# One merged attention stage: prompt items and sample steps interleaved in one program order

### What is the reference?

```python
    s = jnp.einsum('bqhd,bqkhd->bhqk', q, kg, preferred_element_type=f32) * (HEAD_DIM_ATT ** -0.5)
    s = jnp.where(valid[:, None], s, -jnp.inf)
    p = jax.nn.softmax(s, axis=-1)
    o = jnp.einsum('bhqk,bqkhd->bqhd', p.astype(vg.dtype), vg, preferred_element_type=f32)
```

### What does the change do?

The two stages become one. `attention_order` builds two lists of steps, the prompt's and the samples', with a weight for each step, and merges them by the weight done so far, the samples' share counted at 0.8, so that they end when the prompt has a fifth left. Every engine goes through this one order and takes the steps that concern it. To fit both into memory and into the 8 banks of accumulators, buffers shrink: the chunk of keys is 256 instead of 512 (rings of 4 units of 2 pages instead of 4), the row of samples' scores `S` and the prompt's transposed weights `probT` are single instead of double, the prompt's transposes have two banks, shared with its value product and its row of factors, instead of three and one of its own, and its scores have two banks instead of four. A score in two parts of 512 keys has its maximum joined from two. The queries come tile by tile, and the cached values all on GpSimd's queue.

```diff
-class PageStream:
...
+HALF_KEYS = 2 * PAGE
+
+
+def attention_order():
+
+
+    items = [(t, hp) for t in range(NT) for hp in range(H // 2)]
+    chunks = lambda n: range(-(-(items[n][0] + 1) * P // 512))
+    prompt, sample = [], []
+
+    def scores(n):
+        return [(("score", n, c), 0.56 * min(512, (items[n][0] + 1) * P - 512 * c) / 512) for c in chunks(n)]
+
+    for n in range(2):
+        prompt += scores(n) + [(("exp", n, 0), 0.0)]
+    for n, (t, hp) in enumerate(items):
+        coming = scores(n + 2) if n + 2 < len(items) else []
+        prompt.append((("turn", n, 0), 0.22 * (t + 1)))
+        prompt += coming[0:1]
+        prompt.append((("row", n, 0), 0.2))
+        prompt.append((("value", n, 0), 0.22 * (t + 1)))
+        prompt += coming[1:]
+        if coming:
+            prompt.append((("exp", n + 2, 0), 0.0))
+    NH = PAST // HALF_KEYS
+    IT = DB // 2
+    keys = lambda i: [(("s_keys", 2 * i + b2, 0), 0.9) for b2 in range(2)] if i < IT * NH else []
+    weights = lambda it: [(("s_turn", it, g), 0.45) for g in range(NPG // 4 + 1)]
+    sample += [(("s_prep", 0, 0), 1.0)] + keys(0)
+    for it in range(IT):
+        for c in range(NH):
+            sample += keys(it * NH + c + 1) + [(("s_score", it, c), 1.1)]
+            if it:
+                sample.append((("s_value", it - 1, c), 1.0))
+        if it:
+            sample += [(("s_value", it - 1, NH), 0.3), (("s_scale", it - 1, 0), 1.0), (("s_out", it - 1, 0), 0.3)]
+        sample += [(("s_score", it, NH), 0.5), (("s_max", it, 0), 3.0), (("s_exp", it, 0), 3.0)] + weights(it)
+    for c in range(NH + 1):
+        sample.append((("s_value", IT - 1, c), 1.0))
+    sample += [(("s_scale", IT - 1, 0), 1.0), (("s_out", IT - 1, 0), 0.3)]
+    total = [sum(w for _, w in x) for x in (prompt, sample)]
+    order, at, done = [], [0, 0], [0.0, 0.0]
+    lists = prompt, sample
+    while at[0] < len(prompt) or at[1] < len(sample):
+        i = min((i for i in range(2) if at[i] < len(lists[i])), key=lambda i: done[i] / total[i] * (1.0, 0.8)[i])
+        step, w = lists[i][at[i]]
+        order.append(step)
+        at[i] += 1
+        done[i] += w
+    return items, order
...
+def stage_prompt_attention(k):
...
+    nc, a = k.nc, k.a
+    items, order = attention_order()
...
+    kT = k.view(m.take(4 * SEQ), 4, SEQ)
+    V = k.view(m.take(NT * AW), NT, AW)
+    S = k.view(m.take(LS), LS)
...
+    m = Map(k.z_at)
+    prob = [k.view(m.take(2 * SEQ), 2, SEQ) for _ in range(2)]
+    kp = [k.view(m.take(2 * AW), 2, AW) for _ in range(KV_RING)]
+    vp = [k.view(m.take(2 * AW), 2, AW) for _ in range(KV_RING)]
+    kts = [k.view(m.take(4 * HALF_KEYS), 4, HALF_KEYS) for _ in range(KV_RING)]
+    probT = k.view(m.take(2 * SEQ), 2, SEQ)
...
+    s_scores, values_out, row_out = k.psum[6][:, 0:HALF_KEYS], k.psum[turn_banks[0]][:, 0:P], k.psum[turn_banks[1]][:, 0:P]
+    s_out = k.psum[7][:, 0:2 * P]
+    parts = [(2 * P, 4 * P), (4 * P, SEQ)]
...
+    before = lambda n: group_end[n - 1] if n else 0
+
+    def load_pages(q, unit, cache, ring, sems):
+        i, b2 = divmod(unit, 2)
+        it, c = divmod(i, NH)
+        for p in range(2):
+            at = (2 * it + b2) * NPG + 2 * c + p
+            page = q.value_load(k.table[0:1, at:at + 1], min_val=0, max_val=cache.shape[1] - 1)
...
         @block.sync
         def _(sp):
...
+
+            def load_queries(t):
+                sp.dma_start(q_ring[t % 2], qv[:, :, t * P:(t + 1) * P]).then_inc(q_in[t % 2], 16)
...
+            def load_part(i):
+                lo, hi = (0, 4 * P) if i == 0 else parts[1]
...
+
+            for u in range(2):
+                load_pages(sp, u, a["cache_k"], kp, k_landed)
+            for t in (2, 3):
+                load_queries(t)
+            load_part(0)
+            for u in range(2, KV_RING):
+                load_pages(sp, u, a["cache_k"], kp, k_landed)
+            load_part(1)
+            for kind, x, y in order:
+                if kind == "s_keys" and x + KV_RING < 2 * IT * NH:
+                    sp.wait_ge(s_turned_a, uses_a[kind, x, y] + 1)
+                    sp.wait_ge(s_turned_v, uses_v[kind, x, y] + 1)
+                    load_pages(sp, x + KV_RING, a["cache_k"], kp, k_landed)
+                if kind == "score" and x >= EARLY_ITEMS:
+                    t, hp = items[x]
+                    if hp == H // 2 - 1 and y == len(widths(t)) - 1 and t + 2 < NT:
+                        sp.wait_ge(scores, score_no[x, y] + 1)
+                        load_queries(t + 2)
 
         @block.gpsimd
         def _(pool):
+            pool.memset(qblk, 0.0).then_inc(zero, 1)
             pool.memset(second[:, 0:P], 0.0).then_inc(laid, 1)
             pool.tensor_copy(second[:, P:2 * P], k.b["attn_causal"]).then_inc(laid, 1)
-            for n in range(early_values):
-                if n == 0:
-                    pool.wait_ge(made, EARLY_ITEMS)
-                k.stream.load_values(pool, n)
+            pool.wait_ge(made, EARLY_ITEMS)
+            for u in range(KV_RING):
+                load_pages(pool, u, a["cache_v"], vp, v_landed)
+            for i in range(IT * NH - 2):
+                pool.wait_ge(v_used, i + 1)
+                for u in (2 * i + KV_RING, 2 * i + KV_RING + 1):
+                    load_pages(pool, u, a["cache_v"], vp, v_landed)
 
         @block.tensor
...
+            def score(n, c):
...
+                w = widths(t)[c]
...
+                if t >= 2 and hp == 0 and c == 0:
+                    pe.wait_ge(q_in[t % 2], 16 * (t // 2))
...
+                if score_no[n, c]:
+                    pe.wait_ge(maxed, 2 * score_no[n, c])
+                for i in range(2):
+                    rows = slice(i * HD, (i + 1) * HD)
+                    last = pe.matmul(k.psum[score_banks[i]][:, 0:w], qs[rows], ks[rows, hp, c * 512:c * 512 + w], start=True, stop=True)
...
             def turn(n):
                 t, hp = items[n]
                 pe.wait_ge(exped, 2 * (n + 1))
...
-                            last = pe.transpose(k.psum[bank_of(at)][:, (j % 4) * P:(j % 4 + 1) * P], prob[n % 2][:, i, j * P:(j + 1) * P], k.c["ident"])
+                for g, w in enumerate(widths(t)):
+                    for i in range(2):
+                        if g:
+                            pe.wait_ge((kept_v, kept_a)[i], before(n) + g)
+                        elif n:
+                            pe.wait_ge((out, row_kept)[i], n)
+                        for j in range(w // P):
+                            at = g * 512 + j * P
+                            last = pe.transpose(k.psum[turn_banks[i]][:, j * P:(j + 1) * P], prob[n % 2][:, i, at:at + P], k.c["ident"])
                         last.then_inc(turned, 1)
...
+            def row(n):
                 pe.wait_ge(widened, n + 1)
-                pe.transpose(k.psum[bank_of(at)][:, 0:P], wide[n % 2], k.c["ident"]).then_inc(turned, 1)
-
-            def values(n):
+                pe.wait_ge(kept_a, group_end[n])
+                pe.transpose(row_out, wide[n % 2], k.c["ident"]).then_inc(row_turned, 1)
+
+            def value(n):
                 t, hp = items[n]
-                if n == EARLY_ITEMS:
-                    pe.wait_ge(v_in[0], 16)
-                if hp == 0 and t and t in first:
-                    pe.wait_ge(v_in[first[t]], 16)
+                if n >= EARLY_ITEMS and hp == 0:
+                    pe.wait_ge(v_in[part_of(t)], 16)
                 vs = k.early_v if n < EARLY_ITEMS else V
-                pe.wait_ge(kept_v, kept_through(n, 0))
-                pe.wait_ge(kept_a, kept_through(n, 1))
-                if n:
-                    pe.wait_ge(out, n)
+                pe.wait_ge(kept_v, group_end[n])
+                pe.wait_ge(kept_a, group_end[n])
                 for j in range(t + 1):
                     for i in range(2):
                         h = 2 * hp + i
-                        last = pe.matmul(k.psum[7][i * HD:(i + 1) * HD, 0:P], vs[:, j, h * HD:(h + 1) * HD], probT[n % 2][:, i, j * P:(j + 1) * P],
+                        last = pe.matmul(values_out[i * HD:(i + 1) * HD, :], vs[:, j, h * HD:(h + 1) * HD], probT[:, i, j * P:(j + 1) * P],
                                          start=(j == 0), stop=(j == t))
                 last.then_inc(made, 1)
...
+            def s_keys(u):
+                pe.wait_ge(k_landed[u % KV_RING], 32 * (u // KV_RING + 1))
+                for half in range(2):
+                    n = (uses_v if half else uses_a)["s_keys", u, 0]
+                    if n:
+                        pe.wait_ge(s_kept_v if half else s_kept_a, n)
+                    elif half:
+                        pe.wait_ge(prep, 2 * H + 1)
+                    for i in range(4):
+                        p, j = 2 * half + i // 2, i % 2
+                        last = pe.transpose(k.psum[s_banks[half]][:, i * PAGE:(i + 1) * PAGE], kp[u % KV_RING][:, j, p * P:(p + 1) * P], k.c["ident"])
+                    last.then_inc(s_turned_v if half else s_turned_a, 1)
+
```

(269 more changed lines are left out.)

374 lines of the change are left out of this document (76 added, 298 removed).

### Where does the old version spend its time?

One profiled execution on the slowest core, in us unless ns is written; L12 is line 12 of the kernel. 1 busy time (PEld: TensorE's weight loads), 2 busy tenths in 40 slices (PEclk: granted clock), 3 DMA queues, 4 the chain that ended last, 5 costly groups with the idle time before them and its releaser, 6 DMA issues. The chain is left out here.

```text
span 2053.3 us, 34867 instructions
## 1 busy us (share of the span) xinstructions
PE 1840.0 (90%) x13377; PEld 1591.3 (77%) x13377; DVE 1193.1 (58%) x2344; ACT 682.1 (33%) x1376; POOL 280.4 (14%) x317
## 2 busy tenths in 40 slices
PE   5999999986588986998786699999999999999997
PEld 5888899986267874566564587999999999999996
DVE  4275488999956546765342367455445544555546
ACT  5332247653523322553332244212112212111113
POOL 5414323211511002001133100000000000000000
PEclk8999999999689986999998799999999999999998
DMA  6224322111010004403899651211111111111102
GB/s 154 74 67 121 96 81 73 31 42 50 13 43 2 3 2 144 170 1 104 264 386 365 219 167 42 82 42 42 42 41 52 42 42 48 66 42 42 42 31 87
DMA packets 121985, 177.43 MB, mean 86 GB/s; under 512 B 33256, under 2 KB 73833, under 8 KB 121692
## 3 DMA queue, kind: packets, MB, share of 16 engines
q1 hardware_dynamic: 104476, 118.05, 17.7%
q0 software_dynamic: 17344, 57.16, 8.8%
HBM read 156.64 MB, written 18.01 MB: 85 GB/s over the span
## 5 line engine op out<-in xcount | busy, mean ns | idle before, releaser
L2609 PE MATMUL banks<-front_h_hi,front_w_hi 128*128 128x364 f32 (+2 forms) x744 | 256.7, 345 | 23.8 <-POOL front_w_lo L635 10.3
L2609 PE MATMUL banks<-h_hi,ml_up_hi 128*128 128x364 f32 (+1 forms) x768 | 253.7, 330 | 1.8 <-DVE h_lo L2800 1.8
L2610 PE MATMUL banks<-h_lo,ml_up_hi 128*128 128x364 f32 (+1 forms) x768 | 253.3, 330 | 0.0
L2611 PE MATMUL banks<-h_hi,ml_up_lo 128*128 128x364 f32 (+1 forms) x768 | 253.2, 330 | 0.0
L3037 DVE TENSOR_TENSOR x<-x,banks 128x512 f32<-128x512 f32 x256 | 175.7, 686 | 126.2 <-PE banks L2611 126.0
L2610 PE MATMUL banks<-front_h_lo,front_w_hi 128*128 128x364 f32 (+2 forms) x744 | 249.0, 335 | 0.0
L2611 PE MATMUL banks<-front_h_hi,front_w_lo 128*128 128x364 f32 (+2 forms) x744 | 248.6, 334 | 0.0
L2609 PE MATMUL banks<-ml_down_hi,ml_hid_hi 128*128 128x512 f32 x512 | 199.9, 390 | 2.5 <-DVE ml_hid_lo L3015 2.5
L2610 PE MATMUL banks<-ml_down_lo,ml_hid_hi 128*128 128x512 f32 x512 | 200.0, 391 | 0.0
L2611 PE MATMUL banks<-ml_down_hi,ml_hid_lo 128*128 128x512 f32 x512 | 199.9, 390 | 0.0
L299 DVE TENSOR_SCALAR_CACHE_REDUCE work<-arena,work 128x384 bf16<-128x384 f32 (+5 forms) x194 | 176.1, 957 | 1.0 <-issue 0.3
(11 more groups left out here) (457 smaller groups left out, 3332.6 us busy)
## 6 DMA issues: line engine op xcount, KB each, us to landing
upper<-in_cache_k SPq DMA_DIRECT2D x128, 256.0 KB, 6.2
upper<-in_cache_v POOLq DMA_DIRECT2D x112, 256.0 KB, 5.8
arena<-in_w_up SPq DMA_DIRECT2D x32, 512.0 KB, 4.2
arena<-in_w_down SPq DMA_DIRECT2D x32, 512.0 KB, 5.6
work<-in_w_in POOLq DMA_DIRECT2D x30, 512.0 KB, 4.6
op_raw<-in_w_out SPq DMA_DIRECT2D x24, 512.0 KB, 3.7
arena<-in_x_prompt SPq DMA_DIRECT2D x8, 512.0 KB, 5.2
upper<-in_cache_v SPq DMA_DIRECT2D x16, 256.0 KB, 5.2
```

The source lines that it names most:

```text
L2609: pe.matmul(out, lh, rh, start=start, stop=False)
L2610: pe.matmul(out, lh, rl, start=False, stop=False)
L2611: return pe.matmul(out, ll, rh, start=False, stop=stop)
```

### How fast was the old version?

| item | value |
|---|---|
| median of 3 runs | 2053.21 us |
| profiled execution: own time, span | 2055.06 us, 2053.3 us |
| granted TensorE clock, mean | 0.945 |
| TensorE busy | 1840.0 us (90%) |
| VectorE busy | 1193.1 us (58%) |
| ScalarE busy | 682.1 us (33%) |
| last product of the prompt's attention, first of the samples' (timeline) | 951.4 us, 952.08 us |

### Did it help?

Run time went up by 3.9%.

The changed kernel took 2132.51 us (median of 4 runs, 2131.27 to 2136.27) against 2054.04 us of the kernel before: ratio 1.0387, 95% interval 1.0366 to 1.0407. It is slower by 78 us, outside the range that was predicted and on the other side.

What follows compares the result with a forecast made beforehand. TensorE's products were taken to bound the merged stage at some 275 us; 32 us of uncovered items, 10 at the end and 10 on pages made 327 instead of 352 us, so 2025 us for the kernel, range 1993 to 2054.

Steps and rivals of the forecast that it cites:

- the range that was predicted: Whole kernel: 1993 to 2054 us around 2025 us; chances 0.75 faster, 0.08 within 0.3%, 0.17 slower.
- The merge was to remove TensorE's 68 idle us: Both attentions, 352 us: TensorE's 68 idle us go, so far as one stream's work covers the other's waits.
- About 1 us per item uncovered, 32 us, from the smaller buffers: Merged stage, 32 items: transposes, copies and products share two banks, leaving about 1 us each uncovered, 32 us.
- TensorE's products were a floor of 284 us, or 275 with the clock at 0.96: Merged stage: products nearly unchanged, so TensorE's 284 us are the floor, some 275 at a clock of 0.96 or above.
- Some 10 us at the end, where the prompt runs alone: End of the merged stage, with only the prompt's steps left: some 10 us added to the floor.
- Some 10 us on pages, as the transfers no longer bind on average: Start and samples' last values: some 10 us of page waits; transfers, spread over 300 us, no longer bind on average.
- 275 + 52 = 327 us: Merged stage: TensorE's 275 us plus 52 us for uncovered items, the end and pages, against 352 us before.
- The way to a slower end that I had named: In-order queues couple the streams: about 1.5 us 64 times added to 284, stage 380 us, kernel about 2080; slower 0.17.
- the expected gain: Attention stage, from 352 to 327 us: a gain of about 25 to 30 us.

### Why was the prediction wrong?

**The main cause.** The merged program order was right for TensorE and wrong for VectorE, which serves it. VectorE made each item's row of factors (0.4 us) behind the masked maxima of an item two places ahead (1.4 us), where the kernel before had made it ahead of the maxima and an item early; and TensorE, which takes its steps in order, stood 32.7 us in 26 waits for it. With this one step moved ahead on VectorE, the kernel fell from 2132.5 to 2088.5 us. ScalarE's exponentials ahead of its copies cost a further 8 us (2080.7 us with both moved; 12 us when moved alone), and the samples' last value products, put close together while their pages came a round trip at a time, 25 us (2055.3 us with these spread as well). 44, 8 and 25 us are 77 of the 78 us lost; with all three mended the ratio to the kernel before is 1.0001 (0.9987 to 1.0014).

**The merge was to remove TensorE's 68 idle us, as one stream covers the other's waits.** Right in kind. With the interleaving undone and all else kept (in turn: all steps of the prompt, then all of the samples), the changed kernel took 2276.15 us, 144 us more; with the queues mended, that is both the row and the exponentials moved, it took 2144.8 us in turn, 64 us more than interleaved (2080.7), or some 90 us more than interleaved with the last values spread.

**About 1 us per item uncovered, 32 us, from the smaller buffers.** This is the step that failed. In the stage, the prompt's weight transposes idled 36.3 us (5.1 before) and the row of factors 33.6 us, 69.9 us or 2.2 us per item. And the reason was wrong for most of it: I looked at which buffers became single, and not at what stands ahead of a step in the queue of the engine that serves it. The row's wait was one of order alone: with every buffer left as it was and this step moved, 1.8 us stayed. ScalarE's share of the transposes' waits fell from 16.7 to 0.2 us when its exponentials went behind its copies, with the same banks; but its order had been the same before the change, without such a wait, so that the order made it only together with the new arrangement of the transposes (one bank per head, the heads by turns, instead of three banks in rotation). VectorE's share, 16.0 us for its copies against 4.5 before, neither move took away (15.8 us); for this part the smaller buffers remain the likelier reason, which no run shows. The prompt alone, in turn, fell from 295 to 169 us by the two moves, against 141 before the change.

**TensorE's products were a floor of 284 us, or 275 with the clock at 0.96.** The term was mis-sized by 45 us: busy time in the stage was 320 us, as the granted clock fell to 0.85 (and by the mean clock of 0.91 in the stage before, 283.7 us come to 269 at 0.96, not 275). So far as the runs show, the waits lowered the clock: when only the row of factors was moved, 34.4 us of idle time and 11.6 us of busy time went together. It is plainest with the interleaving undone, where from 820 to 880 us the clock stayed at 0.50, its lower level of 1.2 GHz, though no wait was longer than 1.9 us:

```profile
820.00:880.00 60.00, 39.63 (x170) 21.60 (x170) 20.30 (x86) 17.06 (x59) 4.38 (x8) 0.50 0.37 126
```

In the kernel before, the same stretch had 54.32 us busy at 0.94; in turn with both steps moved it had 51.73 at 0.78. The Trainium skill, TensorE: Matmul & The Clock Gate, section "A second HAM failure mode: psum-queue depth-cycling", tells of a kernel that cycles through accumulator banks and whose frequent short pauses between groups of products make the clock go back and forth between its two levels. This trace agrees in part: with no wait above 2.0 us, the clock was 0.70 on average from 880 to 1080 us and 0.59 to 0.93 in its stretches of 20 us, but from 820 to 880 us it did not leave the lower level. Not all of the 45 us is the clock: with everything mended TensorE was still busy for 293.6 us at 0.92, 10 us more than before, in 3384 recorded products instead of 3112. The 272 more are the samples' scores and masks, which the halved chunk cuts into twice as many.

**Some 10 us at the end, where the prompt runs alone.** In the last 51 us of the stage TensorE idled 20.9 us, twice that, at a clock of 0.83.

**Some 10 us on pages, as the transfers no longer bind on average.** The average did fall (211 to 173 GB/s), but the waits for pages stayed (28.4 us before, 27.9 after). With rings of half the size the last values were used one chunk per 5.5 us (1157.5 to 1185.1 us for six chunks, so five steps), and between 1140 and 1190 us TensorE waited 20.3 us in six waits for them. Spread over the last fifth of the prompt's work, they left one wait of 2.5 us. In the kernel before, the last iteration's value products had waited for pages only once:

```profile
1146.57 1.96 PE L2461 MATMUL banks<-upper,work 128*32 128x128 f32 x64 [0.94 <-DMA upper<-in_cache_v]
```

There half of these pages came on SyncE's queue into the key ring, free by then. The change gave up this second way when it put all values on GpSimd's queue; neither that way nor the larger ring was put back alone.

**The sum.** 275 + 52 = 327 us was forecast for the stage, and 431 us were measured: 45 us in the busy time, 59 us in the idle time. The way to a slower end that I had named, 380 us by waits of each stream for the other's copies, had the right side and only part of the mechanism: the large waits were the prompt's for its own steps.

**Where the expected gain went.** Even with the orders mended the merge brought nothing. In turn, with mended queues, the two parts took 169 and 266 us against 141 and 205 us before: all that the change did beside the interleaving (smaller buffers, a halved chunk, twice the steps, another way of loading) cost 88 us (2144.8 against 2056.6), and the interleaving and the spread values earned some 90 us. In the stage of the mended kernel TensorE idled 56.4 us instead of 68.3 and was busy 293.6 us instead of 283.7. Which buffer costs what was not tried. The Trainium skill, Perfetto Trace Analysis, section "Matmuls" under "Optimizing Tensor Performance", advises rotating independent products through different PSUM banks so that the evacuation of one overlaps the next; by that rule the prompt's transposes, cut to one bank per head, would be the loss. The trace bears it out for a part: with a later item's maxima ahead of VectorE's copy, the transposes that need the copied bank waited 1.39 us with one bank per head, and 0.34 us in an item of the kernel before, with three banks. In the last item, with nothing ahead of the copy, it was 0.41 us with one bank per head.

### What carries over to other kernels?

When two streams are merged into one program order, check for every engine, not only for the busiest, what stands ahead of a step that this one waits for: a 0.4 us step behind 1.4 us of work for later cost 44 us here. Check it again where buffers shrink: ScalarE's order, harmless with three banks in rotation, cost 8 to 12 us with one per head. Price what a merge takes by running the streams in turn with the merged layout: the gain of interleaving has to exceed that price. And a chain of short waits is to be priced twice, as idle time and as the clock that it loses (34.4 and 11.6 us for the one step).

### What was not expected of the hardware?

The clock's part was large, and I had counted idle time alone. With the interleaving undone, items of 6 to 8 us with a wait of some 1.6 us for the row of factors and one of some 0.6 us for a bank kept TensorE at 0.50 from 820 to 880 us. Over the whole of the prompt's part, nearly the same number of products took 199.6 us of busy time there (1089 records at 0.65), 140.9 us with the queues mended (1092 at 0.88), and 127.9 us in the kernel before (1086, at 0.93).
